# First experts' weights asked for piece by piece as room comes free, two rows of expert 1 in scratch, expert 29 in quarters, gate halves begun on their own

**Trace summary.** The page is one execution under the profiler, slowest core; times in us unless marked ns, Lnnn a source line. Parts: engine busy times, 40 slices in busy tenths (PEclk is TensorE's granted clock), DMA queues, the critical chain, the costliest instruction groups (busy, mean ns, idle before and its releaser), DMA issues.

```text
span 1243.4 us, 15249 instructions
## 1 busy us (share of the span) xinstructions
PE 1163.2 (94%) x6030; PEld 553.0 (44%) x6030; DVE 410.4 (33%) x940; ACT 202.5 (16%) x447; POOL 97.8 (8%) x136
## 2 busy tenths in 40 slices
PE   5999999999999999999999898989999898989897
PEld 3886888874433333333343333333433333333332
DVE  0698778774412121212132121212122221212123
ACT  2312233333110101010111111110101111111102
POOL 1002664441000000000000000000000000000000
PEclk9999999999999999999999999999999999999999
DMA  9901453339999999999999999999999999999996
GB/s 372 386 15 49 178 219 136 136 102 378 427 433 429 429 428 431 430 431 434 432 433 427 433 427 435 428 425 429 425 435 430 431 430 430 432 430 433 423 425 245
DMA packets 36394, 456.37 MB, mean 367 GB/s; under 512 B 4832, under 2 KB 5360, under 8 KB 15368
## 3 DMA queue, kind: packets, MB, share of 16 engines
q1 hardware_dynamic: 34480, 451.82, 86.1%
q0 software_dynamic: 1568, 3.98, 1.0%
q10 hardware_dynamic: 312, 0.11, 0.0%
HBM read 454.56 MB, written 1.34 MB: 367 GB/s over the span
## 4 chain that ended last, share of the span: by engine, by line
PE 56%; DMA 40%; DVE 2%; issue 1%; ACT 1%; SPq 0%; ACTq 0%; DVEq 0%
DMA ring<-in_w_gu 39%; PE bank L541 25%; PE bank L578 5%; PE bank L660 4%; PE bank L772 2%; PE bank L762 2%; PE bank L869 2%; PE bank L503 1%; PE bank L771 1%; PE bank L493 1%; PE bank L670 1%; PE bank L655 1%; PE bank L711 1%; PE bank L601 1%; PE bank L528 1%
## 5 line engine op out<-in xcount | busy, mean ns | idle before, releaser
L541 PE MATMUL bank<-ring,front 128*64 128x512 f32 x2048 | 468.5, 613 | 39.6 <-DMA ring<-in_w_gu 39.6
L541 PEld LDWEIGHTS bank<-ring,front 128*64 128x64 f32 x2048 | 146.1, 140 | 359.8 <-issue 288.3
L1364 DVE TENSOR_SCALAR front<-bank 128x512 f32<-128x512 f32 x32 | 22.1, 692 | 516.6 <-PE bank L541 516.6
L578 PE MATMUL bank<-front 128*64 128x512 f32 x512 | 113.4, 595 | 8.1 <-ACT front L994 8.1
L578 PE MATMUL bank<-ring,front 128*64 128x512 f32 x512 | 113.4, 595 | 5.2 <-ACT front L994 5.2
L986 ACT ACTIVATE front<-front 128x512 f32<-128x512 f32 x32 | 20.2, 630 | 523.1 <-DVE front L1364 523.1
L1387 DVE COPY front<-bank 64x512 f32<-64x512 f32 x32 | 21.9, 683 | 165.3 <-PE bank L578 165.3
L578 PEld LDWEIGHTS bank<-front 128*64 128x64 f32 x512 | 35.3, 137 | 75.9 <-issue 64.0
L578 PEld LDWEIGHTS bank<-ring,front 128*64 128x64 f32 x512 | 36.5, 137 | 71.9 <-issue 71.4
L503 PE MATMUL bank<-front 128*128 128x512 f32 x136 | 62.9, 605 | 0.9 <-DVE front L1387 0.9
L1481 DVE SCALAR_TENSOR_TENSOR front<-front 128x286 f32<-128x286 f32 x120 | 58.8, 540 | 0.5
(11 more groups left out here) (259 smaller groups left out, 1011.9 us busy)
## 6 DMA issues: line engine op xcount, KB each, us to landing
ring<-in_w_gu SPq DMA_DIRECT2D x54, 4096.0 KB
ring<-in_w_down SPq DMA_DIRECT2D x32, 2048.0 KB, 19.2
front<-in_w_down SPq DMA_DIRECT2D x32, 2048.0 KB, 19.7
ring<-in_w_gu SPq DMA_DIRECT2D x18, 2048.0 KB
ring<-in_ada_w SPq DMA_DIRECT2D x24, 1024.0 KB, 11.1
ring<-in_w_in SPq DMA_DIRECT2D x5, 2048.0 KB, 19.8
ring<-in_w_out SPq DMA_DIRECT2D x1, 4096.0 KB, 13.5
ring<-in_w_gu SPq DMA_DIRECT2D x4, 1024.0 KB
```

Source lines behind the costliest of these rows:

```text
L541: last = pe.matmul(ps[r][64 * hf:64 * hf + 64, :], xT[:, k, S * q:S * q + S], wgu[:, k, r * F + hf * 512:r * F + hf * 512 + 512], start=Fa ...
L578: last = pe.matmul(ps[2][64 * c:64 * c + 64, :], actT[:, m, 64 * hf:64 * hf + 64], wdn[q][hf][:, m, c * 512:(c + 1) * 512], start=(k == 0) ...
```

**Starting point.**

| What | Value |
|---|---|
| median of 3 runs | 1245.08 us (1242.78 to 1247.4) |
| profiled execution: time, span | 1245.22 us, 1243.4 us |
| TensorE busy | 1163.2 us (94%) |
| VectorE, ScalarE busy | 410.4 us (33%), 202.5 us (16%) |
| moved by DMA | 456.37 MB, mean 367 GB/s |
| chain that ended last | TensorE 56%, DMA 40% (`w_gu` 39%), VectorE 2% |

**Task.**

```python
def expert_block(args):
    idx, g, e = args
    xb = tok_pad[idx]
    gu = xb @ p['w_gu'][e] + p['b_gu'][e]
    x_glu, x_lin = gu[:, :D_FF], gu[:, D_FF:]
    x_glu = jnp.minimum(x_glu, SWIGLU_LIMIT)
    x_lin = jnp.clip(x_lin, -SWIGLU_LIMIT, SWIGLU_LIMIT)
    act = x_glu * jax.nn.sigmoid(SWIGLU_ALPHA * x_glu) * (x_lin + 1.0)
    out = act @ p['w_down'][e] + p['b_down'][e]
    return out.astype(jnp.float32) * g[:, None]
```

**Patch.**

- SyncE reloads `x` and asks for expert 0's first four rows ahead of its wait for the state copies (`st_ev`), each row as the last modulation products free its slot. Expert 0's rows 4 and 5 are asked for when half of `wout` is used, rows 6 and 7 when all of it is.
- Rows 2 and 3 of expert 1 are loaded into eight dead scratch pieces of 256 KB each (`spare`), and expert 1 computes them first. Their slots in `wgu` take expert 2's rows 2 and 3.
- The gate-up weights of expert 29 come in four transfers of two rows, as those of 30 and 31 did.
- VectorE takes the gate half of the activation (`glu`) as soon as the gate half of the product is whole (`glu_mm`), not after both halves (`gu_used`).
- One more filler product (`keep_clock`) stands after the router's first sums. Two of the convolution's semaphores become one.

```diff
+        spare = (((r_mod[:, 0:512], r_mod[:, 512:1024]), (r_u[:, 0:512], r_u[:, 512:1024])),
+                 ((r_S, r_mid[:, 392:904]), (r_kk[:, 512:1024], r_S0)))
...
@@ -392,27 +395,48 @@
                 sp.dma_start(ada_slot[:, c % 4, :], ada_w[k * P:(k + 1) * P, 2048 * (b + 1):2048 * (b + 2)])\
                     .then_inc(in_ada[c % 4], 16)
 
+            sp.wait_ge(s["ex"], Q)
+            sp.dma_start(x1, x_in.rearrange("(g p) d -> p g d", p=P)).then_inc(s["in_x1"], 16)
+
+            sp.wait_ge(s["prep"], Q)
+            for k in range(4):
+                sp.wait_ge(s["ada_acc"], 13 + k)
+                load_gu_part(sp, 0, k, 0, 16, 1)
+
             sp.wait_ge(s["st_ev"], 2 * Q)
             for d, out in enumerate((st_f, st_b)):
                 sp.dma_start(out.rearrange("(q h) i j -> (h i) q j", h=2), stS[:, d]).then_inc(s["stored"], 16)
-
-            sp.wait_ge(s["ex"], Q)
-            sp.dma_start(x1, x_in.rearrange("(g p) d -> p g d", p=P)).then_inc(s["in_x1"], 16)
-
-            sp.wait_ge(s["prep"], Q)
-            sp.wait_ge(s["ada_acc"], 16)
-            load_gu(sp, 0, 0)
 
             sp.wait_ge(s["st_mm"], Q)
             sp.wait_ge(s["a2b"], 64)
             for hf in range(2):
                 load_dn(sp, 0, 0, hf)
+
+            def load_spare(k, r, hf):
+
+                sp.dma_start(spare[k - 2][r][hf], gu_src(1, k, k + 1)[:, 0, r * F + hf * 512:r * F + hf * 512 + 512])\
+                    .then_inc(in_gu[3 + k], 16)
+
             sp.wait_ge(s["gn_out"], Q)
             load_dn(sp, 1, 1, 0)
+            sp.wait_ge(s["mod_out"], 64)
+            for hf in range(2):
+                load_spare(2, 0, hf)
+            sp.wait_ge(s["stored"], 32)
+            load_spare(3, 0, 0)
+            load_spare(3, 0, 1)
+            sp.wait_ge(s["wout_half"], 1)
+            load_gu_part(sp, 0, 4, 1, 32)
             sp.wait_ge(s["mix_mm"], 2 * G)
-            load_gu(sp, 0, 1)
+            load_gu_part(sp, 0, 6, 1, 32)
+            sp.wait_ge(s["x1_ss"], 4)
+            for hf in range(2):
+                load_spare(2, 1, hf)
             sp.wait_ge(s["logits"], 2 * G)
             load_dn(sp, 1, 1, 1)
+            load_spare(3, 1, 0)
+            sp.wait_ge(s["selm"], 2)
+            load_spare(3, 1, 1)
 
...
-            def load_pairs(base):
-                for k0, rows in ((0, 1), (1, 1), (2, 2), (4, 2), (6, 2)):
-                    sp.wait_ge(s["gu_used"], base * KC + (k0 + rows))
-                    load_gu_part(sp, 1, k0, k0 // 4, 16 * rows, rows)
-                with sp.Fori(0, AHEAD) as i:
+            def load_first():
+
+                for k0 in range(2):
+                    sp.wait_ge(s["gu_used"], k0 + 1)
+                    load_gu_part(sp, 1, k0, 0, 32, 1)
+                sp.wait_ge(s["gu_used"], 4)
+                load_gu_part(sp, 2, 2, 7, 64)
+                for k0 in (4, 6):
+                    sp.wait_ge(s["gu_used"], k0 + 2)
+                    load_gu_part(sp, 1, k0, 1, 32)
+                next_dn(0, 2, 0)
+                sp.wait_ge(s["gu_used"], KC + 4)
+                load_gu_part(sp, 2, 0, 0, 64)
+                sp.wait_ge(s["gu_used"], 2 * KC)
+                load_gu(sp, 2, 1)
+                next_dn(1, 3, 1)
+                next_gu(2, 3)
+
+            def load_pairs(base, first=False):
+                if first:
+                    load_first()
+                else:
+                    for k0, rows in ((0, 1), (1, 1), (2, 2), (4, 2), (6, 2)):
+                        sp.wait_ge(s["gu_used"], base * KC + (k0 + rows))
+                        load_gu_part(sp, 1, k0, k0 // 4, 16 * rows, rows)
+                with sp.Fori(int(first), AHEAD) as i:
...
-                with sp.Fori(AHEAD + 2, E // 2 - 1) as i:
+                with sp.Fori(AHEAD + 2, E // 2 - 2) as i:
                     next_gu(base + i * 2 - 1, i * 2)
                     next_dn(base + i * 2 - 2, i * 2, 0)
                     next_gu(base + i * 2, i * 2 + 1)
                     next_dn(base + i * 2 - 1, i * 2 + 1, 1)
-                for e, parts in ((E - 2, ((0, 0, 2), (2, 2, 2), (1, 4, 2), (3, 6, 2))),
+                next_gu(base + E - 5, E - 4)
+                next_dn(base + E - 6, E - 4, 0)
+                for e, parts in ((E - 3, ((0, 0, 2), (2, 2, 2), (1, 4, 2), (3, 6, 2))),
+                                 (E - 2, ((0, 0, 2), (2, 2, 2), (1, 4, 2), (3, 6, 2))),
                                  (E - 1, ((0, 0, 2), (2, 2, 2), (1, 4, 2), (3, 6, 1), (4, 7, 1)))):
                     for at, k0, rows in parts:
                         sp.wait_ge(s["gu_used"], base * KC + (e - 1) * KC + (k0 + rows))
                         load_gu_part(sp, e, k0, at, 32 if at > 1 else 64, rows)
-                    if e == E - 2:
-                        next_dn(base + (E - 4), E - 2, 0)
-                next_dn(base + (E - 3), E - 1, 1)
-
-            load_pairs(0)
+                    next_dn(base + e - 2, e, e % 2)
+
+            load_pairs(0, first=True)
...
-        def pe_pair(pe, base, i, last_pair=False, turn=0):
+        def pe_pair(pe, base, i, last_pair=False, turn=0, late=(), first=False):
...
-                for k in range(KC):
+                for k in (2, 3, 0, 1, 4, 5, 6, 7) if first and q == 1 else range(KC):
+                    in_spare = first and q == 1 and k in (2, 3)
                     if k % 4 == 0:
                         pe.wait_ge(in_gu[k // 4], arrived)
-                    if last_pair and k in (2, 6):
-                        pe.wait_ge(in_gu[2 if k == 2 else 3], turn * 64 + (32 * q + 48))
+                    if in_spare:
+                        pe.wait_ge(in_gu[3 + k], 80)
+                    if first and q == 1 and k == 4:
+                        pe.wait_ge(in_gu[7], 80)
+                    if q in late and k in (2, 6):
+                        pe.wait_ge(in_gu[2 if k == 2 else 3], turn * 96 + (32 * (2 * last_pair + q) + 16))
                     if last_pair and k == 7 and q == 1:
                         pe.wait_ge(in_gu[4], turn * 32 + 48)
                     for r in range(2):
                         for hf in range(2):
-                            last = pe.matmul(ps[r][64 * hf:64 * hf + 64, :], xT[:, k, S * q:S * q + S],
-                                             wgu[:, k, r * F + hf * 512:r * F + hf * 512 + 512],
+                            rows = spare[k - 2][r][hf] if in_spare else wgu[:, k, r * F + hf * 512:r * F + hf * 512 + 512]
+                            last = pe.matmul(ps[r][64 * hf:64 * hf + 64, :], xT[:, k, S * q:S * q + S], rows,
                                              start=False, stop=(k == KC - 1))
+                            if (k, r, hf) == (KC - 1, 0, 1):
+                                last.then_inc(s["glu_mm"], 1)
                     last.then_inc(s["gu_used"], 1)
...
+                if (k, g) == (Q - 1, 1):
+                    last.then_inc(s["wout_half"], 1)
...
             sum_logits(0)
+            keep_clock(1)
             turn_h2(1)
...
-            with pe.Fori(0, E // 2 - 1) as i:
+            pe_pair(pe, 0, 0, first=True)
+            with pe.Fori(1, E // 2 - 2) as i:
                 pe_pair(pe, 0, i)
-            pe_pair(pe, 0, E // 2 - 1, last_pair=True)
+            pe_pair(pe, 0, E // 2 - 2, late=(1,))
+            pe_pair(pe, 0, E // 2 - 1, last_pair=True, late=(0, 1))
...
         def dve_pair(v, base, i, last_pair=False):
             n = base + i
             for q in range(2):
+                v.wait_ge(s["glu_mm"], n * 2 + (q + 1))
+                v.tensor_scalar(glu, ps[0], 7.0, None, ALU.min).then_inc(s["glu_ready"], 1)
                 v.wait_ge(s["gu_used"], n * 16 + KC * (q + 1))
-                v.tensor_scalar(glu, ps[0], 7.0, None, ALU.min).then_inc(s["glu_ready"], 1)
                 v.tensor_scalar(lin, ps[1], 7.0, -7.0, ALU.min, ALU.max).then_inc(s["lin_ready"], 1)
```

More of the change, by code:

```diff
@@ L80, in tap_order @@
     return order
-FRONT = 28112 + 384
+FRONT = 28112 + 384 + 8
 class Steps:
@@ L132, in build @@
         g2 = take(512)
-        r_mid = take(128 + 768)
+        r_mid = take(128 + 768 + 8)
         top_ra = top[0] + 1032 + 512
@@ L172, in build @@
         w2, a2 = r_L[:, 3072:3584], r_L[:, 3584:4096]
-        mids = view(r_mid[:, 128:], "p (a t) -> p a t", a=3)
+        mids = view(r_mid[:, 128:896], "p (a t) -> p a t", a=3)
         sgw = view(r_ra, "p (n t) -> p n t", n=8)
@@ L289, in build @@
             yx_ev p_mm p_ev e_mm w_mm w_ev sa_mm sa_ev y_mm o_ev st_mm st_ev ada_acc mod_t mod conv
-            cm_mm c_cen c_sq cv_mm c_std c_n2 c_sig c_out vt_mm vt bo gn_mm gn_cen gn_sq gv_mm gn_std
-            gn_out mix_mm mix_ss mix_rs mix_rec gtb mul1 x1 rs_2 a2b b2b h2 h2T_tr h2T logits selm negm
+            cs_mm glu_mm c_cen c_sq c_std c_n2 c_sig c_out vt_mm vt bo gn_mm gn_cen gn_sq gv_mm gn_std
+            gn_out mix_mm mix_ss mix_rs mix_rec wout_half mul1 x1 rs_2 a2b b2b h2 h2T_tr h2T logits selm negm
```

(13 more changed lines are left out.)

**Outcome.** Run time stayed within half a per cent, down by 0.35%.

The changed kernel takes 1240.44 us in the median of 20 runs (1239.39 to 1244.11); the kernel before, run 20 times beside it, 1245.45 us (1242.73 to 1249.25). The ratio is 0.9965, 95% interval 0.9957 to 0.9974: faster by 5.0 us in the medians, by 0.35% in the ratio. (The ratios here are those on record with their intervals; they need not be the quotient of the two medians, which is 0.9960 here.) The profiled execution has a span of 1237.7 us against 1243.4.

The account below looks back on a forecast made before the run. The prediction took the DMA queue, with its fixed number of bytes, to bound the kernel from about 271 to 1228 us. Sum: 1245.1 - 7.3 (early start) - 1.5 (tail), about 1236 us, range 1231 to 1241.

Parts of the forecast that it names:

- both terms of the sum: Gains taken off 1245.1 us: 7.3 us from the early queue start, 1.5 us at the kernel's end.
- the queue bounds the kernel: From about 271 to 1228 us the DMA queue, carrying a fixed number of bytes, was said to limit the kernel.
- the start comes 7 us earlier: Before the experts: expert 0's load, asked for row by row, begins near 264 us instead of 271.
- the reload of `x` saves 2.4 us more: Before the experts: the 1 MB reload moves ahead of expert 0's load into the idle stretch, 2.4 us of queue time.
- about 2 us of it are lost: At expert 0's start the queue waits for rows that experts 0 and 1 release; 7 to 7.5 us remain.
- front term: Early queue start and reload of x, less the loss at expert 0's start: 7.3 us in the sum.
- the spare rows are the room: At expert 0's start: two spare rows (2 MB, 4.9 us) keep the early start from running dry.
- the tail: At the kernel's end: expert 29's quarters, up to 3.5 us, and earlier gate halves, about 0.7, counted as 1.5 us together.
- the modulation rows could make the router late: Before the experts: smaller transfers hold up rows, experts start 3 to 5 us late, 1249 us; chance of slower 0.06.

Follow-up runs that it names:

- run 20: Not a label: part of "run 20 times", said of the kernel before, unchanged, measured beside the changed kernel; median 1245.45 us.

**Why the prediction was right in direction and wrong in size.**

The main cause of the measured 5.0 us is the early start of the weight queue. With the reload of `x` and expert 0's first rows put back behind the state copies, and all else of the change kept, the kernel took 1246.12 us against 1246.05 before, a ratio of 1.0006 to the kernel before; with the two spare rows left out instead it kept its gain, 1240.54 us, ratio 0.9964. The first of these shows that the gain needs the early start, not what the early start is worth alone, as the spare rows then stand ahead of expert 0's last rows and TensorE idled 3.6 us for them. The measured time lies at the upper edge of the predicted range; both terms of the sum were too large.

- That the queue bounds the kernel, and that its start sets the end: right. The last gate-up weights of expert 4 landed 3.8 us earlier, and with the early start undone nothing of the gain was left.
- That the start comes 7 us earlier and the reload of `x` saves 2.4 us more, 9.4 us together: right as far as 275 us, where the changed kernel had moved 4.1 MB more, 9.6 us at 430 GB/s.
- That about 2 us of it are lost, when expert 0 starts and the queue waits for room: this is the step that failed, in size and place. Of this lead over the kernel before, counted in us of queue time, 5.0 us were lost between 275 and 300 us, before any expert runs, and 0.4 us after. SyncE still stands 16.0 us in its old wait for the broadcast modulation rows before it asks for more. Before, expert 0's 4 MB and the broadcasts filled that time; moved forward, the 4 MB were through by 277 us, and the wait lasted from 271 to 287 us. Also, the 8 KB stores that the broadcasts need now run beside those 4 MB and took 5.6 us instead of 1.8, so that the broadcasts were asked for later. The queue moved 140 GB/s in 275 to 280 us where it had moved 457. With one 2 MB transfer put ahead of that wait (and no spare rows) the same 5 us moved 402 GB/s, and 8.1 us of lead were left at 300 us, where the change has 4.6 and the change without spare rows 4.5. So the front term, the early start less its loss, was 4 to 5 us, not 7.3.
- That the spare rows are the room without which the early start runs dry: wrong for this kernel, since without them it took 1240.54 us. It holds for the longer lead that was forecast: with 2 MB ahead of the wait, the kernel took 1239.41 us with the spare rows and 1242.66 without, and without them the lead fell from 8.1 us at 300 us to 4.7 at 360. Another 2.2 us of lead went in 820 to 860 us of that execution, so the difference in time is not all shown to be theirs.
- That the tail (quarters for expert 29, earlier gate halves) is worth 1.5 us: not borne out. With both undone the kernel took 1241.46 us, ratio 0.9968 against 0.9965 with them; the intervals leave room for about a microsecond. Either way TensorE finished its last down product at the same time within 0.3 us; the tail only moved its last wait from gate-up weights to expert 31's down weights.
- That the modulation rows could make the router late and the experts with it, to 1249 us: it did not happen in the change, because of the very wait that cost the lead. With that wait taken out it did: expert 0 started at 326.05 us instead of 316.17, and the kernel took 1248.79 us.

Open: how much filling the gap is worth in time. The kernel with 2 MB ahead of the wait and the spare rows stands at a ratio of 0.9946 (0.9927 to 0.9964), the change at 0.9965 (0.9957 to 0.9974), and the two intervals overlap. Open too is what the earlier experts are worth beside the early queue: expert 0 began at 316.17 us instead of 318.82, at a granted clock of 1.00 instead of 0.79 in 300 to 316 us, and the filler product that may have kept the clock up stayed in every run.

The profiled span moved further (5.7 us) than the landing of the weights (3.8 us). Up to 1.7 us of these 1.9 are not the queue's: in the kernel before, 32 products behind TensorE's last wait took 8.78 us at a granted clock of 0.57 instead of 7.09, and TensorE ran from there to the end. The tail is not the cause: with it undone the same products took 7.09 us, and the profiled span was 1237.9 us. How many other executions of the kernel before lose this time is not known.

**What to carry to other kernels.**

Where an ordered queue bounds the kernel, an earlier request is a gain only as far as the next wait in that queue: follow the program order past the moved request and ask what the queue carries while its issuer stands in the waits that were not moved. A wait that looks like lost queue time may be holding large transfers back from small ones on the path; move a measured amount ahead of it (2 MB kept the router in time, everything made it 10 us late) instead of taking it out. Extra buffer room is worth testing by itself: here it changed nothing that could be measured until more was moved ahead.

**What the runs showed of the hardware.**

- A store of 8 KB beside 4 MB of loads on another queue took 5.6 us to land, 1.8 us when it ran ahead of them (medians of four).
- The queue had little left to gain in rate: from about 310 us on, the slices of 31 us but the last moved 423 to 435 GB/s in the kernel before and 417 to 435 in the changed one. The Trainium skill's page "DMA: Bandwidth & Descriptors", section "Specifications", gives a fabric ceiling of 435 GB/s. These slices agree; short stretches read above it (457 GB/s in 275 to 280 us, at a DMA share of 1.10) and are rough.
- After a wait of 2.60 us for weights the granted clock in the kernel before was 0.57 for 4 us, and 32 products took 8.78 us instead of 7.09. With expert 29's weights in halves and the gate halves late, as before, a wait of 0.99 us ahead of the same products left it at 1.00.
- With the wait for the broadcast rows taken out, TensorE was busy 0.67 us of the 5 from 305 to 310 us, and the granted clock, shown here with the next stretch, was 0.50, its lower level of 1.2 GHz. It was 0.56 in the 5 us after, with TensorE busy throughout, and 1.00 in the 5 us behind those:

```profile
305.00:310.00 5.00, 0.67 (x4) 0.70 (x4) 2.82 (x5) 0.14 (x1) 0.00 (x0) 0.50 1.07 341
310.00:315.00 5.00, 5.00 (x26) 2.45 (x25) 4.68 (x10) 2.86 (x8) 0.00 (x0) 0.56 0.94 311
```
